# Hybrid decoder layer on eight cores: three-operand forms on VectorE, another order in the opening, and the decode rows' down-projection in column tiles

## The chip, the cores and the metric

One Trainium2 chip, all eight NeuronCores, one launch, no exchange between the cores. Each core takes one of the eight prompts (2048 tokens) and 16 of the 128 decode tokens. The metric is the device time of the slowest core in microseconds (us). The profile shows one execution, on its slowest core (core 7) where nothing else is said; other cores of the same execution are named. Engines: PE is TensorE (PEld its weight loads), DVE is VectorE, ACT is ScalarE, POOL is GpSimd, SP is SyncE, which issues most DMAs.

## The reference

Cut to what matters (`D_MODEL` 1024, `D_FF` 2816, 32 groups of 16 channels with 64 complex states each):

```python
def _s5_mixer(u, h0_re, h0_im, a_re, a_im, log_dt, b_re, b_im, c_re, c_im, d_skip, w_glu):
    a = lax.complex(a_re, a_im); dt_a = jnp.exp(log_dt)[:, None] * a
    a_bar = jnp.exp(dt_a)
    b_bar = ((a_bar - 1.0) / a)[:, :, None] * lax.complex(b_re, b_im)
    bu = jnp.einsum('gph,nlgh->nlgp', b_bar, u)
    _, h = lax.associative_scan(_lin_rec_op, (a_seq, bu), axis=1)
    h = h + jnp.exp(steps * dt_a)[None] * h0[:, None]
    y = jnp.real(jnp.einsum('ghp,nlgp->nlgh', lax.complex(c_re, c_im), h)) + d_skip * u
    y = jax.nn.gelu(y); y = y * jax.nn.sigmoid(y @ w_glu)
    return y, h[:, -1].real, h[:, -1].imag

def _layer(x, ...):                       # once for the prompt, once for the decode rows
    proj = _rmsnorm(x, norm_mix_g) @ w_in
    u, v = proj[..., :512], proj[..., 512:]
    y_s5 = _s5_mixer(u, ...)              # heads with a state
    y_pool = _pool_mixer(v, ...)          # trailing means over 2/4/8/16 tokens, minus the token
    x = x + concat([y_s5, y_pool]) @ w_out
    hup = _rmsnorm(x, norm_ffn_g) @ ffn_w_up
    conv = ffn_conv_b + sum(ffn_conv_w[k] * seq[:, k:k + l] for k in range(3))
    x = x + (jax.nn.gelu(conv[..., :D_FF]) * conv[..., D_FF:]) @ ffn_w_down
    return x                              # then a final RMSNorm
```

## The kernel before, in words

The program is written by hand as one instruction stream per engine; the order of the code is the order of the engine, and named semaphores (`s_...`) tie the streams together.

**Stages.** The prompt is cut into four blocks of 512 tokens (`b` = 0 to 3). For a block: normalise the rows (`square1`, `inv1`, `normed1`), transpose them on PE (`norm1_tr`, L558), project with `w_in` (`in_proj`, L576; the first block at L666), copy `u` and `v` out of PSUM (`evac_in`). `u` goes to DRAM and back in another layout (`u_out`, `u_in` on SP: the scratch `um`, then the tile `u8`, in block 1 `u8b`). PE makes chunk states (`chunk_states`, L591), DVE rotates them with the tables `tabc` and `tabs`, runs two scans (L1312, L1314) and rotates back into `Hb` (L1325 to L1336). PE adds the part within a chunk (`within_chunks`, L608 and L609) and the part from the states (`from_states`, L621). ACT applies gelu (`gelu_y`, L910), and the result goes to DRAM and back (`y_out`, `y_in`: scratch `ym`, then tile `yg`). Then come the gate (`gate_proj`, L637), the output projection (`out_proj`, L649), the residual and the second norm. After the blocks, 44 up-projection units (`up`, L804) run with taps on DVE and a product on POOL, and at the end the down-projection (L843): 17 row tiles in the order of the list `DT`, each with 22 slices of depth times two halves of 512 columns, 44 matmuls, into one of four PSUM bank pairs (`DB`). Behind each tile DVE adds the residual (L1459), ACT squares (L1111), POOL takes the inverse root (L1473, L1475), DVE scales (L1463) and SP stores. The tile `"s"` holds the core's 16 decode rows: its stationary operand `actS` has 16 columns instead of 128, and it stands second to last in `DT`.

**The opening.** Before block 0 the tables are made. DVE computes `G0` (L1178 to L1181), then `Gp` (L1187 to L1190) and `C8` (L1220 to L1227). POOL waits for `G0` (`s_g0`), makes the angles `tang` and `tred` (L1493 to L1504), from which ACT makes `tabs` and `tabc`; then POOL makes `Dkh` and `Dkl` (L1509, L1511, from the small input `dk`), `rdec` (L1513, L1516), issues the loads of `pool_w` and `w_glu`, and takes the inverse roots for row tiles 4 to 11 (`inv1`). ACT normalises tiles 4 and 5 (L868) and then copies the transposed `Gp` to `B8` (L981, four pieces). PE makes the short kernel `k` (L689) after the second piece of `B8` frees its banks; ACT and DVE turn it into `KB` (L985; L1236, with `Dkl`), which goes to DRAM and comes back as `T8s`, and ACT (L995) and POOL (L1536) copy that into `T8m` for `within_chunks`. DVE then makes the trailing sums of block 0 (`pool_sums`, L1196 to L1203, and `pool_less`, L1211 to L1217) and goes to block 0's rotation (L1288). POOL loads `w_out` in two halves (L1533, L1541); the second waits, besides others, until `u8b` of block 1 has landed (`s_u8`).

**Order around the change.** DVE, ACT and POOL each work strictly in the order of the code, so an instruction that waits holds everything behind it on its engine. PE matmuls may name a place in the array (`tile_position`): the chunk states use column halves (64 columns each), the decode rows' readout (L771, L772) column quarters (32 each).

Of the kernel before, what the change touches and what calls it, by code (L numbers as in the profile page):

```python
# [11 lines left out]
ALU = mybir.AluOpType  # L12
# [7 lines left out]
NS = 16  # L20
# [32 lines left out]
def build_program():  # L53
# [98 lines left out]
    pt1 = sb("pt1", [128, NQ, T8, 16], F32, W_)  # L152
# [202 lines left out]

    DT = list(range(15)) + ["s", 15]

# [190 lines left out]
    def _(e):  # L548
# [278 lines left out]
        for j, t in enumerate(DT):  # L827
            if j >= 4:
                e.wait_ge(s_xd2, j - 3)
            else:  # L830
                e.wait_ge(*freed[j])
            if t == 8:
                e.wait_ge(s_prod, 2 * NF)
            if t == "s" or t == 15:
                e.wait_ge(s_ax, 2)
            o = bank(DB[j % 4], 2)
            for k in range(NF):
                if j == 0:
                    e.wait_ge(s_prod, unit[(k, 0)] + 1)
                a = actS[:, k, :] if t == "s" else actT[:, k, t * 128:(t + 1) * 128]  # L840
                for h in range(2):
                    oo = o[0:NS, h * 512:(h + 1) * 512] if t == "s" else o[:, h * 512:(h + 1) * 512]
                    ins = e.matmul(oo, lhsT=a, rhs=w_dn[:, k, h * 512:(h + 1) * 512], start=(k == 0), stop=(k == NF - 1))  # L843
            ins.then_inc(s_dn)

    @block.scalar
    def _(e):
# [267 lines left out]
    def _(e):  # L1115
        o = Order()
        TT = e.tensor_tensor
        TS = e.tensor_scalar
        STT = e.scalar_tensor_tensor
        bc = lambda a, n: a.unsqueeze(2).broadcast_to([128, NQ, n])  # L1120
        smv = lambda i: sm[:, i, :]
# [55 lines left out]
        for i, (xa, ya, op) in enumerate(((Bre, Bim, ALU.subtract), (Bim, Bre, ALU.add))):  # L1177
            TT(out=pg1[:], in0=bc(smv(WR), 16), in1=xa, op=ALU.mult).then_inc(o.up(s_v))  # L1178
            TT(out=pg2[:], in0=bc(smv(WI_), 16), in1=ya, op=ALU.mult).then_inc(o.up(s_v))
            e.wait_ge(*o.last)  # L1180
            TT(out=G0[:, i], in0=pg1[:], in1=pg2[:], op=op).then_inc(o.up(s_g0))  # L1181
            e.wait_ge(*o.last)
# [3 lines left out]
        for i, (xa, ya, op) in enumerate(((0, 1, ALU.subtract), (1, 0, ALU.add))):  # L1186
            TT(out=pt1[:], in0=pw(PR, 9), in1=wb(G0[:, xa]), op=ALU.mult).then_inc(o.up(s_v))  # L1187
            TT(out=pt2[:], in0=pw(PI, 9), in1=wb(G0[:, ya]), op=ALU.mult).then_inc(o.up(s_v))
            e.wait_ge(*o.last)
            TT(out=f4(Gp[:, i]), in0=f4(pt1[:]), in1=f4(pt2[:]), op=op).then_inc(o.up(s_g))  # L1190
            e.wait_ge(*o.last)
# [91 lines left out]
        for b in range(NBLK):  # L1283
# [183 lines left out]
    def _(e):  # L1467
# [9 lines left out]
        def inv1(n, m=1):  # L1477
            inv_rms(n, x1rows(n), s_sq1, n + m, s_ra1, s_rs1, m)
# [26 lines left out]
        e.wait_ge(s_ptab, 6)  # L1505

        e.wait_ge(s_dk, 16)
        e.wait_ge(s_rs1, 4)
        e.tensor_copy(out=Dkh[96:128, :], in_=Dk[96:128, :]).then_inc(s_dkl)  # L1509
        e.wait_ge(s_dkl, 1)  # L1510
        e.tensor_tensor(out=Dkl[96:128, :], in0=Dk[96:128, :], in1=Dkh[96:128, :], op=ALU.subtract).then_inc(s_dkl)  # L1511
        e.wait_ge(s_dkl, 2)
# [162 lines left out]
```

## Time and profile before

| what | value |
|---|---|
| time, median of 3 runs | 752.32 us (749.55 to 755.28) |
| time of the profiled execution | 753.7 us |
| its span, first to last instruction of the slowest core | 752.7 us |
| spans of the eight cores | 739.8 to 752.7 us |
| PE busy | 670.9 us (89%) |
| DVE busy | 490.6 us (65%) |
| ACT busy | 324.9 us (43%) |
| POOL busy | 212.1 us (28%) |
| chain that ended last, by engine | PE 75%, DVE 10%, POOL 5% |
| chain that ended last, largest lines | L804 40%, L843 21%, L649 5% |

A timeline row reads: start in us, length in us, engine, line, operation, output <- inputs, shapes, count, and in brackets the idle time of the engine before it with what ended that. A row of the chain reads: start, length, what. The 1.0 us between the span and the time of the profiled execution lies outside its instructions.

### The profile page before, as it was taken

The numbers are of one execution on the slowest core, as the hardware profiler recorded it, in microseconds if no ns is written. First come the engines' busy times: TensorE is split into PE (matmuls) and PEld (weight loads), VectorE is DVE, ScalarE is ACT, GpSimd is POOL, SyncE is SP. The second block draws the span as 40 slices with busy tenths as digits, with TensorE's granted clock in tenths as the row PEclk, the third lists the DMA queues.
The fourth block names the chain that finished last, engine by engine and source line by source line (L and its number), as shares of the span: only waits on it lengthen the run. The fifth ranks groups of instructions, "written<-read, shape, count | busy, mean of one in ns | idle before, by whom it ended". The sixth has DMA issues, their size and how long they took to land.

```text
span 752.7 us, 12018 instructions; the slowest of 8 cores (739.8 to 752.7 us)
## 1 busy us (share of the span) xinstructions
PE 670.9 (89%) x4464; PEld 324.6 (43%) x4464; DVE 490.6 (65%) x462; ACT 324.9 (43%) x422; POOL 212.1 (28%) x203
## 2 busy tenths in 40 slices
PE   0657768989788898999999999999999999999995
PEld 0324434545443444444444444444444444444442
DVE  5997986789996565677767777776777632222222
ACT  5959564543624534444454454444444111111111
POOL 2892110110222131643444433334333100000000
PEclk9986888999998999999999999999999999999998
DMA  8927575293763420653353341131110653333210
GB/s 247 340 57 196 125 155 195 86 263 106 197 173 110 148 112 1 113 103 66 57 96 73 57 84 29 30 56 29 29 29 0 203 164 111 106 113 121 86 59 32
DMA packets 35241, 81.97 MB, mean 109 GB/s; under 512 B 4976, under 2 KB 15072, under 8 KB 35152
## 3 DMA queue, kind: packets, MB, share of 16 engines
q1 hardware_dynamic: 26592, 61.11, 25.7%
q0 software_dynamic: 8592, 20.09, 15.5%
q8 instruction: 36, 0.59, 0.3%
q14 instruction: 21, 0.17, 0.1%
HBM read 79.12 MB, written 22.96 MB: 136 GB/s over the span
## 4 chain that ended last, share of the span: by engine, by line
PE 75%; DVE 10%; POOL 5%; issue 4%; DMA 2%; ACT 2%; SPq 1%; DVEq 0%; POOLq 0%; ACTq 0%
PE ps L804 40%; PE ps L843 21%; PE ps L649 5%; PE ps L576 2%; PE ps L637 2%; DVE sb_x L1246 1%; POOL sb_rstd L1475 1%; DMA ym<-sb_yg 1%; POOL sb_tred L1500 1%; DMA sb_s5p<-s5p 1%; PE ps L785 1%; DMA sb_yg<-ym 1%; DVE sb_tB L1312 1%; SPq L420 1%; PE ps L621 1%
## 5 line engine op out<-in xcount | busy, mean ns | idle before, releaser
L804 PE MATMUL ps<-sb_h,sb_w_up 128*128 128x512 bf16 x1408 | 315.6, 379 | 3.4 <-DVE sb_cvt L1270 3.4
L1076 ACT ACTIVATE sb_cvt<-ps,sb_vecs 128x1024 f32<-128x1024 f32 (+1 forms) x88 | 106.0, 1204 | 167.1 <-PE ps L806 90.5
L804 PEld LDWEIGHTS ps<-sb_h,sb_w_up 128*128 128x128 bf16 x1408 | 112.7, 97 | 129.3 <-issue 5.0
L1268 DVE SCALAR_TENSOR_TENSOR sb_cvt<-ps,sb_vecs,sb_cvt 128x1023 f32<-128x1023 f32 (+1 forms) x88 | 112.8, 1282 | 83.1 <-ACT sb_cvt L1076 83.1
L1569 POOL TENSOR_TENSOR sb_actT<-sb_cvt 128x1024 bf16<-128x1024 f32 (+1 forms) x44 | 103.6, 2354 | 204.0 <-DVE sb_cvt L1270 186.1
L843 PE MATMUL ps<-sb_w_dn,sb_actT 128*128 128x512 bf16 x704 | 152.3, 379 | 0.0
L1270 DVE SCALAR_TENSOR_TENSOR sb_cvt<-ps,sb_vecs,sb_cvt 128x1022 f32<-128x1022 f32 x88 | 112.8, 1282 | 10.3 <-DVE sb_cvt L1268 1.4
L843 PEld LDWEIGHTS ps<-sb_w_dn,sb_actT 128*128 128x128 bf16 x704 | 68.8, 98 | 83.1 <-issue 0.4
L1473 POOL TENSOR_SCALAR sb_stae<-sb_stat 128x1 f32<-128x1 f32 (+2 forms) x43 | 15.5, 360 | 291.4 <-ACT sb_yo L1111 143.0
L1111 ACT ACTIVATE sb_yo<-sb_xd 128x1024 f32<-128x1024 f32 (+1 forms) x17 | 18.0, 1057 | 130.3 <-DVE sb_xd L1459 130.3
L1459 DVE TENSOR_TENSOR sb_xd<-sb_xd,ps 128x1024 f32<-128x1024 f32 (+1 forms) x17 | 20.7, 1220 | 64.9 <-PE ps L843 64.9
L806 PE MATMUL ps<-sb_h,sb_w_up 128*128 128x20 bf16 x352 | 61.6, 175 | 0.0
L649 PE MATMUL ps<-sb_w_out,sb_hM 128*128 128x512 bf16 x256 | 56.6, 379 | 4.7 <-DVE sb_x L1246 2.4
L806 PEld LDWEIGHTS ps<-sb_h,sb_w_up 128*128 128x128 bf16 x352 | 33.9, 96 | 42.6 <-issue 1.1
L1463 DVE SCALAR_TENSOR_TENSOR sb_yo<-sb_xd,sb_rstd,sb_g3B 128x1024 f32<-128x1024 f32 (+1 forms) x17 | 21.8, 1284 | 44.8 <-POOL sb_rstd L1475 44.8
L576 PE MATMUL ps<-sb_hT,sb_w_in 128*128 128x512 bf16 x192 | 44.1, 390 | 3.7 <-ACT sb_hT L875 1.4
L1084 ACT ACTIVATE sb_cvt<-sb_cvt 128x1024 f32<-128x1024 f32 (+1 forms) x44 | 46.2, 1051 | 0.0
L649 PEld LDWEIGHTS ps<-sb_w_out,sb_hM 128*128 128x128 bf16 x256 | 24.6, 98 | 34.2 <-issue 5.6
L1475 POOL TENSOR_TENSOR sb_rstd<-sb_stae,sb_mhalf 128x1 f32<-128x1 f32 (+2 forms) x43 | 33.3, 774 | 6.4
L576 PEld LDWEIGHTS ps<-sb_hT,sb_w_in 128*128 128x128 bf16 x192 | 18.8, 100 | 27.0 <-issue 6.7
L924 ACT ACTIVATE sb_xn<-sb_x 128x1024 bf16<-128x1024 f32 x16 | 17.0, 1063 | 30.3 <-DVE sb_x L1246 30.3
L1246 DVE SCALAR_TENSOR_TENSOR sb_x<-ps,sb_x 128x1024 f32<-128x1024 f32 x16 | 19.5, 1221 | 11.9 <-PE ps L649 11.9
(226 smaller groups left out, 620.8 us busy)
## 6 DMA issues: line engine op xcount, KB each, us to landing
sb_x<-x SPq DMA_DIRECT2D x22, 512.0 KB, 8.1
sb_w_up<-w_up POOLq DMA_DIRECT2D x22, 512.0 KB, 5.2
x<-sb_x SPq DMA_DIRECT2D x16, 512.0 KB, 4.2
sb_xd<-x SPq DMA_DIRECT2D x16, 512.0 KB, 5.2
y<-sb_yo SPq DMA_DIRECT2D x16, 512.0 KB, 3.6
sb_w_dn<-w_down POOLq DMA_DIRECT2D x22, 256.0 KB, 6.6
sb_stg<-w_in SPq DMA_DIRECT2D x8, 512.0 KB, 13.5
sb_x1b<-x SPq DMA_DIRECT2D x6, 512.0 KB, 8.4
```

The source lines that it names most:

```text
L576: ins = e.matmul(rb(("i", b, m)), lhsT=w_in[:, k, m * 128:(m + 1) * 128], rhs=hT[:, k, :], start=(k == 0), stop=(k == 7))
L649: ins = e.matmul(o[:, h * 512:(h + 1) * 512], lhsT=hM[:, k, t * 128:(t + 1) * 128], rhs=w_out[:, k, h * 512:(h + 1) * 512], start=(k == 0) ...
L804: ins = e.matmul(o[:, i * 512:(i + 1) * 512], lhsT=w, rhs=h2[2 * u + i][:, k, 0:512], start=(k == 0), stop=(k == 7))
L806: ins = e.matmul(bank(6 + f % 2)[:, gv * 32:gv * 32 + TL], lhsT=w, rhs=h2[3][:, k, BT - 2:BT + 2 + NS], start=(k == 0), stop=(k == 7))
L843: ins = e.matmul(oo, lhsT=a, rhs=w_dn[:, k, h * 512:(h + 1) * 512], start=(k == 0), stop=(k == NF - 1))
L1076: e.activation(out=cvt[:, n % 2, gv, 0:1024 - c0], in_=bank(2 * pair(h), 2)[:, c0:1024], func=AF.Identity, scale=cw(ch, 2), bias=cb(ch)).t ...
L1084: e.activation(out=cvt[:, n % 2, 0, 0:w], in_=cvt[:, n % 2, 0, 0:w], func=AF.Gelu).then_inc(s_gelu)
L1246: STT(out=x2[t][:], in0=rb2(("op", b, t)), scalar=0.5, in1=x2[t][:], op0=ALU.mult, op1=ALU.add).then_inc(o.up(s_xadd))
L1268: STT(out=c1, in0=p1, scalar=cw(ch, 1), in1=c1, op0=ALU.mult, op1=ALU.add).then_inc(o.up(s_v))
L1270: STT(out=c2, in0=p2, scalar=cw(ch, 0), in1=c2, op0=ALU.mult, op1=ALU.add).then_inc(o.up(s_tap))
L1475: e.tensor_tensor(out=rstd[0:r, c:c + m], in0=stae[0:r, c:c + m], in1=mhalf[0:r, 0:1].broadcast_to([r, m]), op=ALU.pow).then_inc(done, m)
L1569: e.tensor_tensor(out=actT[:, f, 1024 * u:1024 * u + w], in0=cvt[:, n % 2, 0, 0:w], in1=cvt[:, n % 2, 1, 0:w], op=ALU.mult).then_inc(s_prod)
```

## The change

Five things. (1) On DVE, 41 operations of two f32 tensors that were `tensor_tensor` become `scalar_tensor_tensor` with a scalar of 1.0 (helper `T3`: `(in0 * 1.0) op in1`): six for `G0`, two for `Gp`, one for `C8`, and in every block the two sums before the scans and the six operations after them, 8 per block. The rows print the helper's line. (2) On POOL, `Dkh` and `Dkl` move ahead of the wait for `G0`, and `inv1(4, 2)` and `inv1(6, 2)` move ahead of the loads of `pool_w` and `w_glu`. (3) On ACT, the normalising of tile 5 moves between the second and third piece of `B8`; on DVE, `pool_sums(0)` moves ahead of the wait for `k` and of `KB`. (4) The second half of `w_out` no longer waits for `u8b`. (5) In the down-projection, tile `"s"` moves from place 15 to place 8 of `DT`; its 22 slices of depth go to four column tiles of 32 in turn (`c = k % 4`), so four partial sums stand in four groups of partitions, and DVE adds them with three more additions, each followed by a wait.

```diff
-    DT = list(range(15)) + ["s", 15]
+    DT = list(range(8)) + ["s"] + list(range(8, 16))
...
             o = bank(DB[j % 4], 2)
+            if t == "s":
+
+                for k in range(NF):
+                    c = k % 4
+                    for h in range(2):
+                        ins = e.matmul(o[32 * c:32 * c + NS, h * 512:(h + 1) * 512], lhsT=actS[:, k, :], rhs=w_dn[:, k, h * 512:(h + 1) * 512],
+                                       start=(k < 4), stop=(k >= NF - 4), tile_position=(0, 32 * c))
+                ins.then_inc(s_dn)
+                continue
...
         evac_in(0, range(8))
         normed1(4)
-        normed1(5)
         for c in range(4):
+            if c == 2:
+                normed1(5)
             e.wait_ge(s_gtr, c + 1)
...
+        T3 = lambda out, in0, in1, op: e.scalar_tensor_tensor(out=out, in0=in0, scalar=1.0, in1=in1, op0=ALU.mult, op1=op)
...
-            TT(out=f4(Gp[:, i]), in0=f4(pt1[:]), in1=f4(pt2[:]), op=op).then_inc(o.up(s_g))
+            T3(out=f4(Gp[:, i]), in0=f4(pt1[:]), in1=f4(pt2[:]), op=op).then_inc(o.up(s_g))
...
         e.wait_ge(s_zero, 5)
+        pool_sums(0)
 
         e.wait_ge(s_kmm, 1)
         e.wait_ge(s_dkl, 2)
...
         TT(out=KB[96:128], in0=kb, in1=Dkl[96:128, :].rearrange("p (q a h) -> p q a h", q=NQ, a=2), op=ALU.add).then_inc(o.up(s_kd))
-        pool_sums(0)
...
-            TT(out=A1, in0=A1, in1=B1, op=ALU.add).then_inc(o.up(s_v))
-            TT(out=C1, in0=C1, in1=D1, op=ALU.subtract).then_inc(o.up(s_v))
+            T3(out=A1, in0=A1, in1=B1, op=ALU.add).then_inc(o.up(s_v))
+            T3(out=C1, in0=C1, in1=D1, op=ALU.subtract).then_inc(o.up(s_v))
...
+            if t == "s":
+                for c in range(1, 4):
+                    TT(out=xd[j % 4][0:r, :], in0=xd[j % 4][0:r, :], in1=bank(DB[j % 4], 2)[32 * c:32 * c + r, :], op=ALU.add).then_inc(o.up(s_v))
+                    e.wait_ge(*o.last)
             TT(out=xd[j % 4][0:r, :], in0=xd[j % 4][0:r, :], in1=bank(DB[j % 4], 2)[0:r, :], op=ALU.add).then_inc(o.up(s_xd2))
...
         inv1(0, 2)
         inv1(2, 2)
+
+        e.wait_ge(s_dk, 16)
+        e.wait_ge(s_rs1, 4)
+        e.tensor_copy(out=Dkh[96:128, :], in_=Dk[96:128, :]).then_inc(s_dkl)
+        e.wait_ge(s_dkl, 1)
+        e.tensor_tensor(out=Dkl[96:128, :], in0=Dk[96:128, :], in1=Dkh[96:128, :], op=ALU.subtract).then_inc(s_dkl)
+        e.wait_ge(s_dkl, 2)
 
         e.wait_ge(s_g0, 2)
...
         e.memset(Hb[:, :, :, 0], 0.0)
+        inv1(4, 2)
+        inv1(6, 2)
         e.wait_ge(s_wic, 8)
...
-        for n in range(4, 12, 2):
+        for n in range(8, 12, 2):
             inv1(n, 2)
...
         e.wait_ge(s_t8a, 1)
-        e.wait_ge(s_u8, 32)
         e.dma_start(out=w_out[:, 4:8, :], in_=k3(w_out_d)[:, 4:8, :]).then_inc(s_wout, 16)
```

On POOL in the opening the rows before are these, from the last operation on the angles to the inverse roots of tiles 4 and 5 (`sb_stae`, `sb_rstd`):

```order
L1504 TENSOR_SCALAR sb_tred<-sb_tred 128x1024
L1509 CAST sb_Dkh<-sb_Dk 32x512
L1511 TENSOR_TENSOR sb_Dkl<-sb_Dk,sb_Dkh 32x512
L1513 MEMSET sb_rdec 128x1040
L1516 COPY sb_rdec<-sb_PRm 128x16x64
L1517 MEMSET sb_Hb 128x32
L1519 MEMSET sb_v_sb 128x4x16
L1520 DMA sb_pool_w<-pool_w 128x4x128
L1521 DMA sb_w_glu<-w_glu 128x4x512
L1473 TENSOR_SCALAR sb_stae<-sb_stat 128x2
L1475 TENSOR_TENSOR sb_rstd<-sb_stae,sb_mhalf 128x2
```

and of the changed kernel, from `Dkl` to the same inverse roots:

```order
L1508 TENSOR_TENSOR sb_Dkl<-sb_Dk,sb_Dkh 32x512
L1514 TENSOR_SCALAR sb_sm<-sb_sm 128x16
L1517 TENSOR_TENSOR sb_tang<-sb_sm,sb_vecs 128x1024
L1519 TENSOR_SCALAR sb_tred<-sb_tang 128x1024
L1521 TENSOR_SCALAR sb_tred<-sb_tred 128x1024
L1523 TENSOR_TENSOR sb_tred<-sb_tred,sb_tang 128x1024
L1525 TENSOR_SCALAR sb_tred<-sb_tred 128x1024
L1527 MEMSET sb_rdec 128x1040
L1530 COPY sb_rdec<-sb_PRm 128x16x64
L1531 MEMSET sb_Hb 128x32
L1487 TENSOR_SCALAR sb_stae<-sb_stat 128x2
L1489 TENSOR_TENSOR sb_rstd<-sb_stae,sb_mhalf 128x2
```

The pair for `Dk` left the place between the angles and `rdec`, and the inverse roots come before the memset of `v_sb` and the two loads.

On DVE, behind `C8`, the rows before are these (`sb_PW` small copies, `sb_KB` the short kernel, `sb_T_101` the trailing sums):

```order
L1230 COPY sb_PW<-sb_PI 128x16
L1236 TENSOR_TENSOR sb_KB<-ps,sb_Dkl 32x512
L1196 TENSOR_TENSOR sb_T_101<-sb_v_sb 128x512
L1200 SCALAR_TENSOR_TENSOR sb_T_101<-sb_v_sb 128x512 x3
L1203 COPY sb_wsum<-sb_T_101 128x4
L1211 SCALAR_TENSOR_TENSOR sb_pooled<-sb_T_101,sb_v_sb 128x496 x4
```

and of the changed kernel:

```order
L1240 COPY sb_PW<-sb_PI 128x16
L1206 TENSOR_TENSOR sb_T_101<-sb_v_sb 128x512
L1210 SCALAR_TENSOR_TENSOR sb_T_101<-sb_v_sb 128x512 x3
L1213 COPY sb_wsum<-sb_T_101 128x4
L1247 TENSOR_TENSOR sb_KB<-ps,sb_Dkl 32x512
L1221 SCALAR_TENSOR_TENSOR sb_pooled<-sb_T_101,sb_v_sb 128x496 x4
```

`KB` moved behind the five operations of the trailing sums.

## Rows read from the trace of the kernel before

**Rows 1.** Spans and mean granted clock of two of the eight cores.

```profile
core 0: 739.8 us, clock 0.977
...
core 7: 752.7 us, clock 0.963
```

**Rows 2.** The chain that ended last, in order of time, core 7.

```profile
99.88 6.45 DMA ym<-sb_yg
106.45 4.75 DMA sb_yg<-ym
...
582.52 161.68 PE ps L843 x748
```

**Rows 3.** Timeline of ACT, core 7: opening and end of block 0.

```profile
55.78 2.19 ACT L868 ACTIVATE sb_xn<-sb_x,sb_rstd 128x1024 bf16<-128x1024 f32 x2 [6.60 <-POOL sb_rstd L1475]
...
89.73 1.15 ACT L868 ACTIVATE sb_xn<-sb_xh,sb_rstd 128x1024 bf16<-128x1024 f32 x1
92.79 1.28 ACT L910 ACT_TABLE_LOAD   x1 [1.91 <-PE ps L621]
```

**Rows 4.** Timeline of POOL, core 7: opening and block 0.

```profile
21.84 0.28 POOL L1493 TENSOR_SCALAR sb_sm<-sb_sm 128x16 f32<-128x16 f32 x1 [3.42 <-DVE sb_G L1181]
...
42.13 2.35 POOL L1509 CAST sb_Dkh<-sb_Dk 32x512 bf16<-32x512 f32 x1 [0.26 <-POOL sb_tred L1504]
44.63 3.01 POOL L1511 TENSOR_TENSOR sb_Dkl<-sb_Dk,sb_Dkh 32x512 f32<-32x512 f32 x1
...
53.07 2.56 POOL L1475 TENSOR_TENSOR sb_rstd<-sb_stae,sb_mhalf 128x2 f32<-128x2 f32 x1
55.71 1.87 POOL L1473 TENSOR_SCALAR sb_stae<-sb_stat 128x2 f32<-128x2 f32 x1
...
91.49 0.75 POOL L1541 DMA_DIRECT2D sb_w_out<-w_out  x1 [13.77 <-DMA sb_u8b<-um]
```

**Rows 5.** Timeline of DVE, core 7: opening and block 0.

```profile
34.33 2.28 DVE L1188 TENSOR_TENSOR sb_pt<-sb_PI,sb_G 128x2048 f32<-128x2048 f32 x1
36.71 4.26 DVE L1190 TENSOR_TENSOR sb_Gp<-sb_pt,sb_pt 128x2048 bf16<-128x2048 f32 x1
...
55.21 2.29 DVE L1227 SCALAR_TENSOR_TENSOR sb_C<-sb_pt,sb_pt 128x2048 bf16<-128x2048 f32 x1 [0.17 <-DVE sb_pt L1221]
...
57.69 0.17 DVE L1230 COPY sb_PW<-sb_PI 128x16 f32<-128x16 f32 x1
61.56 0.70 DVE L1236 TENSOR_TENSOR sb_KB<-ps,sb_Dkl 32x512 bf16<-32x512 f32 x1 [3.71 <-PE ps L689]
...
69.87 1.23 DVE L1288 TENSOR_TENSOR sb_tA<-ps,sb_tabc 128x1024 f32<-128x1024 f32 x1
...
74.66 2.98 DVE L1302 TENSOR_TENSOR sb_tA<-sb_tA,sb_tB 128x1024 f32<-128x1024 f32 x1
```

**Rows 6.** Timeline of PE, core 7: matmuls in column tiles.

```profile
63.13 1.92 PE L591 MATMUL ps<-sb_u,sb_B 128*64 128x64 bf16 x64
...
98.43 1.20 PE L591 MATMUL ps<-sb_u8b,sb_B 128*64 128x64 bf16 x64
...
153.97 0.20 PE L771 MATMUL ps<-sb_HbS,sb_Ccb 128*32 128x16 bf16 x4
154.00 0.19 PE L772 MATMUL ps<-sb_HbS,sb_Ccb 128*32 128x16 bf16 x4
```

**Rows 7.** The chain on core 0 of the same execution, same stage.

```profile
97.75 4.93 DMA ym<-sb_yg
...
102.80 3.67 DMA sb_yg<-ym
```

**Rows 8.** Windows, core 0: stretch, busy us per engine, granted PE clock, DMA share, GB/s.

```profile
106.70:110.32 3.62, 3.62 (x22) 1.72 (x23) 3.41 (x5) 1.75 (x3) 0.00 (x0) 1.00 1.03 415
```

**Rows 9.** Windows, core 7: the same gate projection, and the stretch ahead of it.

```profile
111.44:117.92 6.48, 6.48 (x22) 2.38 (x23) 2.27 (x2) 1.75 (x3) 0.00 (x0) 0.55 0.99 338
106.60:111.40 4.80, 0.05 (x1) 0.00 (x0) 4.59 (x6) 1.88 (x4) 1.38 (x1) 0.90 0.65 179
```

More of the change, by code:

```diff
@@ L839, in _ @@
                     e.wait_ge(s_prod, unit[(k, 0)] + 1)
-                a = actS[:, k, :] if t == "s" else actT[:, k, t * 128:(t + 1) * 128]
                 for h in range(2):
-                    oo = o[0:NS, h * 512:(h + 1) * 512] if t == "s" else o[:, h * 512:(h + 1) * 512]
-                    ins = e.matmul(oo, lhsT=a, rhs=w_dn[:, k, h * 512:(h + 1) * 512], start=(k == 0), stop=(k == NF - 1))
+                    ins = e.matmul(o[:, h * 512:(h + 1) * 512], lhsT=actT[:, k, t * 128:(t + 1) * 128], rhs=w_dn[:, k, h * 512:(h + 1) * 512], start=(k == 0), stop=(k == NF - 1))
             ins.then_inc(s_dn)
@@ L1177, in _ @@
         for i, (xa, ya, op) in enumerate(((Bre, Bim, ALU.subtract), (Bim, Bre, ALU.add))):
-            TT(out=pg1[:], in0=bc(smv(WR), 16), in1=xa, op=ALU.mult).then_inc(o.up(s_v))
-            TT(out=pg2[:], in0=bc(smv(WI_), 16), in1=ya, op=ALU.mult).then_inc(o.up(s_v))
+            T3(out=pg1[:], in0=bc(smv(WR), 16), in1=xa, op=ALU.mult).then_inc(o.up(s_v))
+            T3(out=pg2[:], in0=bc(smv(WI_), 16), in1=ya, op=ALU.mult).then_inc(o.up(s_v))
             e.wait_ge(*o.last)
-            TT(out=G0[:, i], in0=pg1[:], in1=pg2[:], op=op).then_inc(o.up(s_g0))
+            T3(out=G0[:, i], in0=pg1[:], in1=pg2[:], op=op).then_inc(o.up(s_g0))
             e.wait_ge(*o.last)
@@ L1223, in _ @@
             if ri == 0:
-                TT(out=f4(C8[:, 0]), in0=f4(pt1[:]), in1=f4(pt2[:]), op=ALU.subtract).then_inc(o.up(s_cc))
+                T3(out=f4(C8[:, 0]), in0=f4(pt1[:]), in1=f4(pt2[:]), op=ALU.subtract).then_inc(o.up(s_cc))
             else:
@@ L1323, in _ @@
             e.wait_ge(s_scan, o.n[s_scan])
-            TT(out=C1, in0=B1, in1=tabc[:], op=ALU.mult).then_inc(o.up(s_v))
-            TT(out=D1, in0=A1, in1=tabs[:], op=ALU.mult).then_inc(o.up(s_v))
+            T3(out=C1, in0=B1, in1=tabc[:], op=ALU.mult).then_inc(o.up(s_v))
+            T3(out=D1, in0=A1, in1=tabs[:], op=ALU.mult).then_inc(o.up(s_v))
             e.wait_ge(*o.last)
-            TT(out=Hb[:, 0, :, 1:CH + 1], in0=C1, in1=D1, op=ALU.subtract).then_inc(o.up(s_hb))
+            T3(out=Hb[:, 0, :, 1:CH + 1], in0=C1, in1=D1, op=ALU.subtract).then_inc(o.up(s_hb))
             TT(out=HL[:, 0], in0=tC[:, :, CH], in1=tD[:, :, CH - 1], op=ALU.subtract).then_inc(o.up(s_hl))
@@ L1332, in _ @@
             e.wait_ge(s_hl, o.n[s_hl])
-            TT(out=C1, in0=B1, in1=tabs[:], op=ALU.mult).then_inc(o.up(s_v))
-            TT(out=D1, in0=A1, in1=tabc[:], op=ALU.mult).then_inc(o.up(s_v))
+            T3(out=C1, in0=B1, in1=tabs[:], op=ALU.mult).then_inc(o.up(s_v))
+            T3(out=D1, in0=A1, in1=tabc[:], op=ALU.mult).then_inc(o.up(s_v))
             e.wait_ge(*o.last)
-            TT(out=Hb[:, 1, :, 1:CH + 1], in0=C1, in1=D1, op=ALU.add).then_inc(o.up(s_hb))
+            T3(out=Hb[:, 1, :, 1:CH + 1], in0=C1, in1=D1, op=ALU.add).then_inc(o.up(s_hb))
             TT(out=HL[:, 1], in0=tC[:, :, CH], in1=tD[:, :, CH - 1], op=ALU.add).then_inc(o.up(s_hl))
@@ L1505, in _ @@
         e.wait_ge(s_ptab, 6)
[L1507 to L1512, printed above, removed]
         e.memset(rdec[:], 0.0).then_inc(s_zero)
```

## The prediction

> **What bounds the kernel now.** I read the spans of the cores first, then the chain in order of time, then the timelines of ACT, POOL and DVE over the first 112 us, then core 0 beside core 7. The spans show that the time belongs to core 7 alone: core 0 does the same work 12.9 us sooner [rows 1]. The chain shows one unbroken piece of PE at the end, 748 down-projection matmuls in 161.68 us, 0.216 us each, with no wait inside [rows 2]; whatever PE is spared there comes off the time. Ahead of it stand the up-projection, bound by PE and untouched by the change, and the opening with block 0, where the chain runs through POOL, ACT, DVE and DRAM in turn. Three waits there matter. DVE is free at 57.86 us (57.69 + 0.17), then waits 3.71 us for PE's short kernel `k` [rows 5]; PE waits for `B8`, and ACT is late with `B8` because it sat 6.60 us until POOL gave the inverse roots of tiles 4 and 5 [rows 3]. POOL is late because the `Dk` pair (2.35 and 3.01 us) stands ahead of those roots [rows 4]. Then gelu's result goes to DRAM and back: 6.45 + 4.75 us on core 7 [rows 2], 4.93 + 3.67 us on core 0 [rows 7]. And PE, with 0.05 us of work in the 4.80 us ahead of it, does the gate projection at a granted clock of 0.55 in 6.48 us [rows 9]; on core 0 it ran at 1.00 and took 3.62 us [rows 8].
>
> **The change part by part.**
>
> *Down-projection of the decode rows.* Before, its 44 matmuls of 512 columns cost 44 x 0.216 = 9.5 us of PE. After, four column tiles share them. That column tiles run at the same time is in the trace: 64 chunk-state matmuls of 64 columns in two halves take 1.20 us, 0.20 of it the length of the last one, so 16 ns each [rows 6], while 64 columns cost 0.216 x 64 / 512 = 27 ns in the down-projection. The new code sends two matmuls to one tile in a row before it goes to the next. If PE held strictly to that order, only two tiles could overlap and the 44 would take half, 4.75 us. The decode readout was written in the same manner, two to each of four tiles in turn (L771, L772), and there four L771 start together and then four L772 [rows 6]: a matmul that waits for its tile doesn't hold up the next tile. So I take four at once: 11 x 0.216 = 2.4, with 0.2 to get in and out 2.6 us, and a gain of 6.9 us. The bounds: 0 if the tiles queue, 6.9 if they don't; I take the upper end because the readout rows are the nearest in form. Those readout matmuls have 16 columns and not 512, so four full streams at once are seen in no row; that is the doubt.
>
> The Trainium skill (TensorE: Matmul & The Clock Gate, Part 3: Packing small matmuls) gives 2.38 times for three column tiles of 512 columns. By that factor the decode tile would cost 9.5 / 2.38 = 4.0 us, an estimate, and the gain would be 5.5 us. No run here shows three tiles.
>
> The tile's move to place 8 costs nothing: `actS` is long ready (place 4 already waits for DVE's loop behind it). DVE's three further additions at about 1.2 us each stand behind 9.5 us of PE per tile, and the bank is wanted again only four tiles later. The tail behind the last tile stays.
>
> *`Dk` pair, inverse roots, `normed1(5)`, `KB`.* POOL idles 3.42 us ahead of the angles [rows 4]; the pair moves there. As recorded it is 5.36 us, so the angles come 0 to 1.9 us later; I take 1.0, since the recorded lengths hold waits behind DVE's 2048-element operations and DVE has only short ones at 19 to 22 us. Cover for that 1.0: it delays `u`'s way through DRAM and the chunk states (end 65.05 [rows 6]), which DVE reads at 69.87 [rows 5]; DVE will want them at about 66.2, so they are just in time, and if the delay is the whole 1.9, 0.8 us of the gain is lost. The roots of tiles 4 and 5 lose the pair and two DMA issues ahead of them and come some 5 us sooner, so `k` is ready before DVE has made the trailing sums. The wait of 3.71 us on DVE goes. What is late next: `KB` itself, 0.7 us later than before, which delays `T8m`; PE reads that only after the projection of block 1, so nothing. `normed1(5)` behind two pieces of `B8` has PE's transposes of pieces 3 and 4 to hide it.
>
> How much of the 3.7 us reaches the chain? Block 0's states end 3.7 us sooner, but gelu stands on ACT behind the normalising that ends at 90.88, and began at 92.79 [rows 3]. So 1.9 us passes, the rest only if the projection of block 1 also moves. Bounds 0 and 3.7; I take 1.9.
>
> *Second half of `w_out`.* POOL waited 13.77 us for `u8b` and then issued 1 MB at 91.49, into gelu's trip through DRAM [rows 4]. Now it is issued some 14 us sooner and is gone, or nearly, when that trip begins. Core 7's trip legs (11.20 us) should fall to core 0's (8.60): 2.6 us. Bounds 0 and 2.6, as core 0 had that load in its trip too. The price is that `u`'s trip of block 1 now shares the queues; its data is wanted only behind block 0's pooling matmuls, at 98.43 [rows 6].
>
> *Clock.* If `yg` comes by about 106, as the sum of the two terms above says (111.2 - 1.9 - 2.6), PE goes from the projection into the gate with no gap, and the gate costs 3.62 and not 6.48: 2.9 us, bounds 0 and 2.9.
>
> *Three-operand forms.* `C8`'s second half was in this form before: 2.29 us, beside 2.28 for an undisturbed `tensor_tensor` of the same size and type [rows 5]. So nothing, undisturbed. Some of the 41 were stretched by POOL: `Gp` 4.26, a sum of block 0 2.98 where L1288 of the same size takes 1.23 [rows 5], 3.7 us in the two. Whether the new form is held up by a long POOL operation shows nowhere; that it holds POOL up does: POOL's 1.87 us row begins under `C8` and ends 0.08 us after it [rows 4]. I take 0, bounds 3.7 gained and 2 lost.
>
> *Sum* for the profiled execution on core 7: 753.7 - 6.9 - 1.9 - 2.6 - 2.9 = **739.4 us**. That execution stands 1.4 us above the median of the runs. A core such as core 0 would gain only 6.9 + 1.9 and end at 731 us, so core 7's kind stays the slowest.
>
> **Rivals.**
>
> *The opening gives nothing.* For it: the gain must pass through ACT, two DRAM trips and a clock step, each able to absorb it, and the 1 MB is only moved onto another trip. Against: core 0's lead behind the gate projection, 7.6 us (117.92 - 110.32 [rows 8, 9]), is kept and grows to 12.9 by the end [rows 1]. Only the decode tile is left: 753.7 - 6.9 = 746.8.
>
> *The column tiles give half or nothing.* For it: the pair order and streams of 512 columns. Against: the readout rows. Half: 741.6; nothing: 746.3.
>
> *The three-operand form is never held up by POOL.* Then up to 3.7 us more on DVE, of which perhaps 2 pass: 737. Against: it takes both inputs from SBUF as the old form does.
>
> *Slower: the three-operand form runs at half rate.* Place: DVE, block 0 and the rotations of all blocks. Price: twice the 2.28 us per 2048 elements, so 1.1 us more for 1024, 9 us for the eight of a block. Block 0's eight are all on the chain (9), of the other three blocks' 27 us perhaps half: 739.4 + 9 + 13 = 761. It decides once an operation of 1024 elements takes over 2 us. Against it: `C8`'s 2.29 us.
>
> The Trainium skill (Vector Engine (DVE) Microarchitecture Reference, Points that are easy to get wrong) states just this: with two SBUF sources that are not bf16 this form halves its throughput. By that rule the time would be 761; the trace disagrees, with 2.29 us against 2.28.
>
> **How the numbers follow.** Forecast 0.58, within 733 to 744. Opening nothing 0.16, column tiles half or nothing 0.15, never held up 0.06, half rate 0.03; 0.02 for what I don't see. A measurement of this kernel can tell about 1% from no change, so faster means below 744.8. That holds for 0.95 of the forecast, a third of the first rival (some of the opening is kept), two thirds of the second, all of the third: 0.55 + 0.05 + 0.10 + 0.06 = 0.76. Slower is the half rate and the unseen: 0.04. The rest, 0.20, is within 1%. The range runs from 731 (all cores as core 0) to 748 (decode tile alone, with a little lost elsewhere).
>
> **What would show it.** Right: the decode matmuls start about 54 ns apart and the tile takes under 3 us; `KB` has no wait on PE before it; gelu's table load begins near 91; `yg` lands near 106 and the gate runs at a granted clock of 1.00 on core 7. Wrong: the decode matmuls start 108 or 216 ns apart; `B8` still waits; the gate still begins after 110; an operation of the helper's line lasts over 2 us with POOL idle.

## The result, and the profile after

Before, the median is 750.93 us (four runs, 749.00 to 755.28); after, 741.53 us (four runs, 740.64 to 742.11). The ratio is 0.9866, with a 95% interval of 0.9818 to 0.9913: 1.3% faster, and at least 0.9% by the interval. All ratios below leave disturbed runs out on both sides, and so do the medians given with them.

The cores of the profiled execution (742.11 us), with those that answer to [rows 1]:

```profile
core 0: 733.2 us, clock 0.972
core 1: 741.1 us, clock 0.961
...
core 7: 740.4 us, clock 0.965
```

The slowest is now core 1, 11.6 us below core 7 of before. Core 0, the fastest in both, gained 6.6 us, a little less than the 6.9 us that the decode tile gives by itself (next rows). The chain that ended last on core 1, in order of time (start us, us, what), beside [rows 2]:

```profile
86.94 7.42 DMA um<-sb_uJ
...
578.19 75.99 PE ps L850 x352
654.18 2.69 PE ps L842 x44
656.87 76.09 PE ps L850 x352
```

The down-projection took 161.68 us and takes 75.99 + 2.69 + 76.09 = 154.77, so 6.9 us went there. It began at 582.52 and begins at 578.19: only 4.3 us come from everything ahead of it (and 0.4 from the tail behind it). The first row is new: the chain now runs through `um`, block 1's `u` on its way to DRAM.

ACT of core 1, beside [rows 3] (start us, us, line, operation, tiles; in brackets the idle time before it and what ended it):

```profile
51.15 1.15 ACT L875 ACTIVATE sb_xn<-sb_x,sb_rstd 128x1024 bf16<-128x1024 f32 x1 [1.28 <-POOL sb_rstd L1489]
...
73.19 1.91 ACT L1003 ACTIVATE sb_T8m<-sb_T8s 128x2048 bf16<-128x2048 bf16 x1 [2.85 <-DMA sb_T8s<-kd]
75.00 2.04 ACT L896 ACTIVATE sb_uJ<-ps 128x512 bf16<-128x512 f32 x4
...
94.48 1.28 ACT L917 ACT_TABLE_LOAD   x1 [4.90 <-DMA um<-sb_uJ]
```

The wait for the inverse roots fell from 6.60 to 1.28 us. But gelu's table load did not move from 92.79 towards 91: it begins at 94.48, and waits 4.90 us for `um` to land.

POOL of core 1, beside [rows 4], and DVE, beside [rows 5]:

```profile
20.11 0.90 POOL L1506 CAST sb_Dkh<-sb_Dk 32x512 bf16<-32x512 f32 x1 [1.90 <-DMA sb_Dk<-dk]
21.15 1.16 POOL L1508 TENSOR_TENSOR sb_Dkl<-sb_Dk,sb_Dkh 32x512 f32<-32x512 f32 x1
22.81 0.28 POOL L1514 TENSOR_SCALAR sb_sm<-sb_sm 128x16 f32<-128x16 f32 x1 [0.50 <-DVE sb_G L1129]
...
56.54 0.77 POOL L1537 DMA_DIRECT2D sb_w_glu<-w_glu  x1
...
73.23 1.88 POOL L1552 COPY sb_T8m<-sb_T8s 128x2048 bf16<-128x2048 bf16 x1 [0.89 <-DMA sb_T8s<-kd]
...
77.27 0.75 POOL L1556 DMA_DIRECT2D sb_w_out<-w_out  x1
```

```profile
37.68 4.26 DVE L1129 SCALAR_TENSOR_TENSOR sb_Gp<-sb_pt,sb_pt 128x2048 bf16<-128x2048 f32 x1
...
48.13 2.29 DVE L1129 SCALAR_TENSOR_TENSOR sb_C<-sb_pt,sb_pt 128x2048 bf16<-128x2048 f32 x1
...
62.31 0.70 DVE L1247 TENSOR_TENSOR sb_KB<-ps,sb_Dkl 32x512 bf16<-32x512 f32 x1
...
66.11 1.23 DVE L1298 TENSOR_TENSOR sb_tA<-ps,sb_tabc 128x1024 f32<-128x1024 f32 x1
...
70.90 1.24 DVE L1129 SCALAR_TENSOR_TENSOR sb_tA<-sb_tA,sb_tB 128x1024 f32<-128x1024 f32 x1
...
73.44 3.85 DVE L1322 TENSOR_TENSOR_SCAN sb_tB<-sb_rdec,sb_tA 128x1040 f32<-128x1040 f32 x1 [0.17 <-DVE sb_tC L1129]
77.40 2.33 DVE L1324 TENSOR_TENSOR_SCAN sb_tA<-sb_rdec,sb_tC 128x1040 f32<-128x1040 f32 x1
```

The `Dk` pair costs 2.2 us where it stands now, and the angles begin at 22.81 and not 21.84. `KB` has no wait in front of it, and the rotation begins 3.8 us sooner (66.11, 69.87 before). `Gp` is stretched to the same 4.26 us in the new form. The sum of block 0 takes 1.24 us where it took 2.98; but POOL's copy of `T8m` (73.23 to 75.11) now falls on the scan, 3.85 us where the one behind it takes 2.33. So the loss to POOL moved to a later operation, and 1.5 us of it stayed.

SP's queue before, on core 7, then SP's queue and PE of the changed kernel on core 1:

```profile
78.28 5.86 SPq L403 DMA_DIRECT2D um<-sb_uJ  x8
87.69 0.34 SPq L411 DMA_DIRECT2D sb_u8b<-um  x1
94.76 5.79 SPq L420 DMA_DIRECT2D ym<-sb_yg  x8
106.45 0.33 SPq L428 DMA_DIRECT2D sb_yg<-ym  x1
```

```profile
77.13 11.53 SPq L403 DMA_DIRECT2D um<-sb_uJ  x8
94.48 0.33 SPq L411 DMA_DIRECT2D sb_u8b<-um  x1
96.45 5.17 SPq L420 DMA_DIRECT2D ym<-sb_yg  x8
103.42 0.33 SPq L428 DMA_DIRECT2D sb_yg<-ym  x1
```

```profile
98.90 0.58 PE L629 MATMUL ps<-sb_pooled,sb_pool_w 128*128 128x512 bf16 x1 [7.21 <-ACT sb_hT L882]
...
102.19 7.29 PE L576 MATMUL ps<-sb_hT,sb_w_in 128*128 128x512 bf16 x32
```

From the first store of block 1's `u` to the issue of its load back (which waits for the last store) are 17.35 us (77.13 to 94.48), where core 7 before took 9.41 (78.28 to 87.69): the second MB of `w_out` is now issued 0.14 us after that first store. ACT stands at gelu until that last store has landed, so `hT` of block 2's last two tiles is late, and PE idles 7.21 us ahead of the pooling of block 0. Gelu's own trip, from the first store of `ym` to the issue of the load back, fell from 11.69 us to 6.97. The gate follows the projection of block 2 without a gap, from 109.31. Its window, beside [rows 9], and core 7's:

```profile
109.31:112.92 3.61, 3.61 (x23) 1.72 (x22) 3.50 (x4) 2.34 (x4) 0.00 (x0) 1.00 1.04 293
```

```profile
110.92:114.53 3.61, 3.61 (x23) 1.72 (x22) 3.40 (x5) 2.34 (x4) 0.00 (x0) 1.00 1.03 330
```

The gate runs at a granted clock of 1.00, the upper level (2.4 GHz), in 3.61 us, with PE at work up to its start. Core 7 before needed 6.48 us at 0.55, nearly all at the lower level (1.2 GHz), after PE had stood for 4.75 of 4.80 us [rows 9].

### The profile page after: what moved, and what is told of

Read it like the earlier page. It is cut to its first block, busy times and chain, and to the rows that moved or that the text cites. A ratio compares the mean times of both kernels' runs of the same rounds, so it can differ in the third digit from the quotient of the medians.

```text
span 741.1 us, 12023 instructions; the slowest of 8 cores (733.2 to 741.1 us)
## 1 busy us (share of the span) xinstructions
PE 662.3 (89%) x4464; PEld 321.4 (43%) x4464; DVE 493.8 (67%) x465; ACT 324.1 (44%) x422; POOL 212.4 (29%) x203
## 4 chain that ended last, share of the span: by engine, by line
PE 77%; DVE 12%; issue 4%; ACT 2%; DMA 2%; SPq 1%; POOL 1%; DVEq 0%; ACTq 0%; POOLq 0%
PE ps L804 41%; PE ps L850 21%; PE ps L649 5%; PE ps L576 4%; PE ps L637 2%; DVE sb_x L1256 1%; SPq L403 1%; DMA um<-sb_uJ 1%; DVE sb_Gp L1129 1%; DVE sb_pt L1198 1%; DMA sb_s5p<-s5p 1%; DVE sb_pt L1231 1%; DVE sb_pt L1230 1%; DVE sb_pt L1197 1%; PE ps L785 1%
```

## The experiments

The theory after the result: the decode tile gives its full 6.8 us; the reordered opening is used up at gelu, which waits for `um` of block 1, and `um` is held up by the early megabyte of `w_out`. The rival: the trip is as long with any order, and the 3 us beyond the decode tile came from the opening.

The expectations name runs by their number (e1, e2 and so on); each is introduced with it below.

**Column tiles.** The decode tile alone, put into the kernel before (e4; the matmuls and additions as in the change):

```diff
-    DT = list(range(15)) + ["s", 15]
+    DT = list(range(8)) + ["s"] + list(range(8, 16))
...
```

> The kernel before with the decode tile's down-projection in column tiles at place 8 and nothing else. Theory A (the decode tile alone gives 6.8 us, all on the end of the path): 750.9 - 6.8 = 744.1, and the tile takes 2.7 us. Rival (part of it is given back at the tail, where the last tile's store and norm wait for something that the place change moved): 745.5 to 748.

Ratio 0.9906 (0.9869 to 0.9943), median 744.21 us: as expected for the full 6.8 us, though the interval allows 4 to 10. Nothing is lost at the tail: the span ends 8.1 us behind the last down-projection matmul in the changed kernel (656.87 + 76.09 to 741.1) and 8.5 before (582.52 + 161.68 to 752.7). Then the order of the matmuls (e7), and three tiles (e8), in the changed kernel, one run each:

```diff
-                for k in range(NF):
-                    c = k % 4
-                    for h in range(2):
+                for h in range(2):
+                    for k in range(NF):
+                        c = k % 4
```

> The changed kernel with the decode tile's matmuls in the order half, then piece, so that no two in a row go to the same column tile. Theory A (a matmul that waits for its tile doesn't hold up the next tile): 2.6 to 2.7 us as in the changed kernel. Rival (the pair order costs a start per tile): 2.4 to 2.5 us.

```diff
-                    c = k % 4
+                    c = k % 3
...
```

> The changed kernel with three column tiles in place of four for the decode tile. Theory A (tiles run side by side in full): the longest of three has 16 of the 44 matmuls, 16 x 0.216 = 3.5 us, 3.6 to 3.7 with the start and the end. Rival (side by side tiles hold each other up, by a factor of 2.38 for three): 4.0 us.

The chain of the first, then of the second, at the decode tile:

```profile
655.16 2.69 PE ps L842 x44
```

```profile
655.68 3.55 PE ps L842 x44
```

2.69 us in either order, and e7's rival of 2.4 to 2.5 is out: two matmuls in a row to one tile don't hold up the next tile. Three tiles take 3.55 us. The longest of three tiles has 16 matmuls (22 pieces, 8 of them there): 16 x 0.216 = 3.46. The longest of four has 12: 2.59. Both stand 0.1 us under the measured time, so tiles of 512 columns run fully side by side. From 9.5 us the decode tile shrinks by a factor of 2.68 with three column tiles and of 3.53 with four. The Trainium skill (TensorE: Matmul & The Clock Gate, Part 3: Packing small matmuls) gives 2.38 for three; the measurement is above it.

**The form.** All helper calls back to the two-operand form (e3):

```diff
-        T3 = lambda out, in0, in1, op: e.scalar_tensor_tensor(out=out, in0=in0, scalar=1.0, in1=in1, op0=ALU.mult, op1=op)
+        T3 = TT
```

> The changed kernel with all 41 three-operand forms of the helper turned back to tensor_tensor, same operands. Theory A (the form costs and gains nothing, with POOL idle or busy): 741.5, within 1 us; the Gp operations 2.94 and 4.26 us in this form too. Rival (the new form is less held up by POOL): Gp and the operations of block 0 longer in this form, time 743 to 745. Rival (the new form is slower): 739 to 740.

Ratio 0.9872 (0.9844 to 0.9901), as the changed kernel's 0.9866. DVE on core 4, the slowest of its profile, shows the same stretch:

```profile
29.00 2.94 DVE L1200 TENSOR_TENSOR sb_Gp<-sb_pt,sb_pt 128x2048 bf16<-128x2048 f32 x1
...
37.29 4.27 DVE L1200 TENSOR_TENSOR sb_Gp<-sb_pt,sb_pt 128x2048 bf16<-128x2048 f32 x1
```

So the form costs nothing and gains nothing that these runs can tell, whether POOL works beside it or not. The Trainium skill (SBUF — State Buffer, Who interferes with whom) says that a VectorE instruction with two SBUF inputs contends with a GpSimd instruction that reads SBUF, and that the shape of the operation doesn't decide who is held; 4.26 and 4.27 us in the two forms agree.

**Where the second half of `w_out` goes.** First out of both trips, behind the inverse root of the decode tile (e1, and the same kernel once more as e11):

```diff
-        e.dma_start(out=w_out[:, 4:8, :], in_=k3(w_out_d)[:, 4:8, :]).then_inc(s_wout, 16)
         inv1(SAMP1)
+        e.dma_start(out=w_out[:, 4:8, :], in_=k3(w_out_d)[:, 4:8, :]).then_inc(s_wout, 16)
```

> The changed kernel, with the second half of w_out issued on POOL behind the inverse root of the decode tile, some 15 to 20 us later. Theory A (the early second half lengthens block 1's u trip, and gelu's wait for that trip holds ACT and through it PE's projection of block 2): u_out of block 1 lands by about 88 and not 94.4, gelu's table load begins near 89.6 without the wait of 4.90 us on um, PE's projection of block 2 starts near 97.5 and not 102.2, the gate still runs at full clock, and the time is 736 to 738, 4 to 5 us below the changed kernel's 741.5. Theory B (the trip is lengthened by the other loads and the other cores, whatever w_out does): u_out lands after 92, time 741, within 1 us of the changed kernel.

> e1 once more, beside the other two on one chip. Theory A (e1's gain is the kernel's and not the chip's): ratio to the kernel before 0.980 to 0.984, 736.5 to 739.5, below the early issue with the old opening by 4 to 6 us. Rival (e1 was a good draw): 0.985 to 0.988.

Ratios 0.9816 (0.9777 to 0.9854) and, on another chip, 0.9837 (0.9811 to 0.9862); medians 737.40 and 738.44 us. Of the first, SP, ACT and PE on its slowest core, core 4:

```profile
75.14 5.67 SPq L403 DMA_DIRECT2D um<-sb_uJ  x8
85.13 0.33 SPq L411 DMA_DIRECT2D sb_u8b<-um  x1
```

```profile
88.46 1.28 ACT L917 ACT_TABLE_LOAD   x1 [0.73 <-PE ps L621]
```

```profile
96.47 6.86 PE L576 MATMUL ps<-sb_hT,sb_w_in 128*128 128x512 bf16 x31 [0.24 <-issue]
103.17 3.62 PE L637 MATMUL ps<-sb_yg,sb_w_glu 128*128 128x512 bf16 x16
```

`u`'s trip is back to 9.99 us. Gelu no longer waits for `um` but for PE, which waits for DVE's states. The projection of block 2 starts 5.7 us sooner than on core 1 of the changed kernel. Theory A holds. Then the old wait put back (e2):

```diff
+        e.wait_ge(s_u8, 32)
         e.dma_start(out=w_out[:, 4:8, :], in_=k3(w_out_d)[:, 4:8, :]).then_inc(s_wout, 16)
```

> The changed kernel with the old wait for block 1's u8 put back ahead of the second half of w_out, so that it is issued into gelu's trip as before the change. Theory A: u trip of block 1 short as in e1, gelu near 89.6, but the ym and yg legs long again (about 11 us on the slowest core): yg at about 104.5, close to the end of the projection of block 2 at 104.6, so little is lost to it: 737 to 739. Theory B: gelu late as in the changed kernel, then the long trip: 743 to 745, worse than the changed kernel.

Ratio 0.9902 (0.9872 to 0.9932), median 745.15 us: outside theory A's numbers, and at the edge of theory B's, though not for B's reason, since no core's gelu waits for `um`. Gelu was early on seven cores (87.32 to 90.38), but its own trip was long on all eight (10.5 to 14.0 us), and five of them ran the gate below full clock. On core 1, the slowest, gelu itself was late: its table load came at 92.89, behind ACT's work for block 2. Its chain, and the window of its gate:

```profile
101.88 5.03 DMA ym<-sb_yg
...
107.03 4.67 DMA sb_yg<-ym
```

```profile
111.94:117.14 5.20, 5.20 (x22) 2.11 (x23) 2.08 (x2) 1.75 (x3) 0.00 (x0) 0.69 0.99 355
```

SP needs 7.73 us for the eight stores there (5.17 in the changed kernel), and the gate runs at 0.69. I had priced the two legs of the chain and not the stores ahead of them. With both `w_out` halves moved out of the way (e9):

```diff
-        e.dma_start(out=w_out[:, 0:4, :], in_=k3(w_out_d)[:, 0:4, :]).then_inc(s_wout, 16)
 ...
         inv1(SAMP1)
+        e.dma_start(out=w_out[:, 0:4, :], in_=k3(w_out_d)[:, 0:4, :]).then_inc(s_wout, 16)
```

> e1 with the first half of w_out moved too, so that both halves are issued behind the inverse root of the decode tile, near 97. Theory A (the first half, issued near 71, holds up the T8s trip and u's trip of block 1 on the cores that are late, and is worth moving as well): T8s lands by 71 on every core, u_out of block 1 by 84, and the time is 735 to 737, at most 2 us below e1. Rival on the other side (2 MB issued at 97 are not landed when the output projection of block 0 wants them at 121 to 125; one MB took 13 to 18 us there in e1): the output projection waits, 739 to 744.

Ratio 0.9890 (0.9869 to 0.9910): the rival. On core 1 the output projection of block 0 stands for the weights:

```profile
127.73 2.72 PE L649 MATMUL ps<-sb_w_out,sb_hM 128*128 128x512 bf16 x6 [4.92 <-DMA sb_w_out<-w_out]
```

Theory A was right about the length of the trip: `u`'s took 7.1 to 7.4 us on every core, against 10.0 to 12.7 in e1. But no gate began sooner for it (102.25 to 107.48; in e1 101.21 to 105.60), so in e1 that trip no longer sets the pace.

**The opening.** The old order of the opening and the old operand forms, with the decode tile in column tiles, and `w_out` first as early as in the changed kernel (e10), then as late as above (e5):

```diff
-        e.wait_ge(s_u8, 32)
         e.dma_start(out=w_out[:, 4:8, :], in_=k3(w_out_d)[:, 4:8, :]).then_inc(s_wout, 16)
```

> The kernel before with the decode tile in column tiles and the second half of w_out issued without its wait for u8, as in the changed kernel; the opening's order as before. Theory A (the early 1 MB lengthens u's trip of block 1 in this order too, and gelu waits for it, but gelu's own trip is short): gelu ends at 97 to 99, the gate runs at full clock from 109 to 111 on the late cores, 742 to 744, between e4 (744.2) and e5 (740.8), and about the changed kernel's time: the reordered opening gave nothing. Rival (the reordered opening gave the changed kernel its 3 us): 744 to 747, not below e4.

```diff
-        e.wait_ge(s_u8, 32)
-        e.dma_start(out=w_out[:, 4:8, :], in_=k3(w_out_d)[:, 4:8, :]).then_inc(s_wout, 16)
         inv1(SAMP1)
+        e.dma_start(out=w_out[:, 4:8, :], in_=k3(w_out_d)[:, 4:8, :]).then_inc(s_wout, 16)
```

> The kernel before with the decode tile in column tiles and the second half of w_out as late as in e1, but the old order of GpSimd, ScalarE and VectorE in the opening and the old operand forms: e1 without the reordered opening. Theory A (with the 1 MB out of both DRAM trips, PE's projection of block 2 binds and every core runs the gate at full clock, and the reordered opening then passes its 3.7 us on): block 0's gelu near 95 as before, gate from about 106.5 on every core, 740.5 to 742, some 4 us above e1's 737.4. Rival (the opening's gain is lost anyway, and all of e1's comes from where w_out goes): 736.5 to 738.5, the same as e1.

Ratios 0.9888 (0.9873 to 0.9903) and 0.9834 (0.9803 to 0.9865). ACT of the first, on its slowest core, shows the changed kernel's wait without the changed kernel's opening:

```profile
94.99 1.28 ACT L917 ACT_TABLE_LOAD   x1 [4.45 <-DMA um<-sb_uJ]
```

All of them have the column tiles, so they make a table, ratios to the kernel before:

| second half of `w_out` | old opening | new opening |
|---|---|---|
| into gelu's trip (old wait) | 0.9906 | 0.9902 |
| early, into block 1's `u` trip | 0.9888 | 0.9866; 0.9872 with the old form |
| behind both | 0.9834 | 0.9816, 0.9837 |

From the first row to the last the ratio falls by 0.65 to 0.9%, and the intervals of those rows don't overlap; the middle row overlaps the first. Across, the rows differ by 0.2% at most, within the intervals. So where the megabyte is issued decides, once it is behind both trips. The reordered opening by itself can't be told from nothing, but neither from the 1.9 us (0.25%) that were forecast for it. In the last row, where nothing of `w_out` is in the way, I expected it to show. There e5's median, 740.82 us, lies in its theory A's range, but the kernel before took 754.0 us on that chip and 751.9 on e1's; the ratio says the rival. That row stays open.

The traces show why the middle row gains so little. Over the eight cores of each profiled execution (a trip counts from its first store to the issue of its load):

| second half of `w_out` | runs | `u`'s trip of block 1, us | gelu's trip, us | cores with the gate below full clock |
|---|---|---|---|---|
| into gelu's trip | before, e4, e2 | 7.4 to 11.9 | 9.1 to 14.6 | 4, 5, 5 |
| early | e10, changed kernel, e3 | 13.3 to 18.4 | 6.8 to 7.2 | none |
| behind both | e5, e1, e11 | 7.8 to 12.7 | 6.8 to 8.2 | none |

In either opening the early issue shortens gelu's trip, and no core's gate falls below full clock. It also lengthens `u`'s trip, for which gelu then waits: on five cores in e10, on all eight in the changed kernel. With the late issue the last core began its gate at 108.04 in the old opening, and at 105.60 and 109.16 in two executions with the new one.

**What still holds the opening.** Two tries on the kernel with the late `w_out`. ScalarE copies both halves of `T8m`, so that POOL's copy doesn't fall on DVE (e6):

```diff
+        for g in range(2):
+            e.activation(out=T8m[:, g::2], in_=T8s[:, :, g::2, :].rearrange("p j g h -> p g j h"), func=AF.Copy).then_inc(s_t8a)
...
```

> e1 with ScalarE copying both halves of T8m, so that GpSimd's copy no longer falls on VectorE's states of block 0. Theory A (VectorE is the one that sets gelu in e1, and the collision costs 2 us): the sum or scan that took 3.2 to 3.8 us goes back to 1.2 or 2.3, states of block 0 end near 84, but ScalarE has 1.9 us more ahead of u's evacuation, so gelu moves by 0.5 us at most: 736.5 to 737.5. Rival (ScalarE has the slack, and the 2 us pass): 735 to 736. Rival on the other side (u's trip, begun 1.9 us later, now ends last ahead of gelu): 738 to 739.

Ratio 0.9876 (0.9833 to 0.9919), median 743.49 us: slower than all three expectations, though its interval overlaps those of e1 and e11. DVE's states took their 2 us less, but ACT was longer at `T8m` ahead of the evacuation of `u`. On core 5, where the gate began last (111.33):

```profile
76.07 3.71 ACT L1004 ACTIVATE sb_T8m<-sb_T8s 128x2048 bf16<-128x2048 bf16 x2 [4.91 <-DMA sb_T8s<-kd]
```

No core's gelu waits for `um` here. The chain of core 5 runs from the copy and the evacuation behind it to PE's projection of block 1 and so to gelu. So the `T8s` trip is on the path through ACT. It starts from `KB`; so `KB` was put back ahead of the trailing sums (e12):

```diff
-        pool_sums(0)
         e.wait_ge(s_kmm, 1)
...
+        pool_sums(0)
```

> e1 with VectorE's KB back ahead of block 0's trailing sums, as in the kernel before; PE's short kernel is ready by then, so nothing waits. Theory A (the changed kernel's order made KB, and with it T8s's trip, no earlier than before; ScalarE's copy of T8m waits for that trip ahead of u's evacuation of block 1, and so u's trip gained nothing): KB ends near 59 and not 63, T8s is issued 4 us sooner and lands by 67 to 70 on every core, the last u_out of block 1 is issued by 81 on every core, gelu ends by 92, and the time is 734 to 737, ratio 0.977 to 0.981. Rival (T8s lands as late, since its trip is held by the loads beside it, or VectorE's states end last anyway): 737 to 739, as e1.

Ratio 0.9844 (0.9779 to 0.9909), median 739.20 us: no gain, the rival. `KB` was ready and its store issued at 59.04 on core 1 (63.09 in the changed kernel), but that store took longer. So on all eight cores: the store was issued at 56.98 to 59.04 (in e1 61.50 to 63.05), and the load of `T8s` behind it at 63.07 to 65.95 (in e1 63.36 to 66.05). The DMA issues of core 1 in this run, the store and then POOL's load (out<-in, engine, count, KB each, us to landing):

```profile
kd<-sb_KB SPq DMA_DIRECT2D x1, 128.0 KB, 6.6
```

```profile
sb_w_glu<-w_glu POOLq DMA_DIRECT2D x1, 512.0 KB, 8.4
```

On core 1 of the changed kernel that store takes 1.7 us. Here it lands 0.3 us behind `w_glu`, a load of 512 KB that POOL issues at 56.9, and which the change had moved with `pool_w` from 51.69 (core 7 before) to 56.54 (core 1's POOL rows above), behind the inverse roots. That this load holds the store is read from the landing times; a kernel with `w_glu` elsewhere was not run.

No version ran faster, clear of the noise, than the one with the late second half of `w_out`. On the same chip its median is 737.40 us, beside 742.12 for the changed kernel with the two-operand form.

## Why the prediction was right, and where not

The time was forecast at 739.4 and is 741.5, inside the likeliest case; the direction and the largest term were right, and one step was wrong. That the two times lie so close is in part luck: the sum starts from an execution of 753.7, 2.8 us above the median of the four runs. As a gain, 14.3 us were forecast; 11.6 came between the slowest cores of the two profiled executions, and 9.4 between the medians. Of these 9.4 the decode tile's part is shown by itself; the 0.4% between e4 and the changed kernel (0.9906 and 0.9866) is within their intervals and can't be divided among the other parts.

*Decode tile.* Predicted 2.6 us and a gain of 6.9: 2.69 and 6.9, alone 0.9906. The reading of [rows 6] that a matmul waiting for its tile doesn't hold up the next one is confirmed by the two orders. A small slip: 22 pieces in four tiles are 12 matmuls in the longest, not 11. The 44 matmuls start within 2.4 us, some 55 ns apart, as the forecast's sign has it. The half case and the two-at-once case are out.

*Gate at full clock, 2.9 us.* Right: 3.61 us at 1.00 on cores 1 and 7, and on all eight. But it was read from the slow cores alone. Before, four cores (0, 3, 4, 6) had the gate at full clock already, begun at 106.70 to 107.67; now six of the eight begin it after 108, core 3 at 111.03. Which core is late changes from one execution to the next, so this compares the cores as a set: the term holds only for the late ones. For "a core such as core 0" the forecast was 6.9 + 1.9 us and an end at 731; core 0 gained 6.6 and ended at 733.2. And the sign "the gate still begins after 110" came true on core 7 (110.92), at full clock.

*Trip of gelu's result, 2.6 us.* Right in cause: e10, with the wait dropped and the opening as before, has the short trip on all its cores. From the first store to the issue of the load are 7.0 us on core 1 (96.45 to 103.42), 4.7 less than on core 7 before. The load takes 5.0 us and lands near 108.4, not near 106 (the forecast's own sum is 106.7), but it takes no time from the chain any more, since PE is still in the projection of block 2.

*Gelu 1.9 us sooner.* This is the step that failed. "Gelu stands on ACT behind the normalising that ends at 90.88" left out that the function of gelu waits for `um` of block 1 too, since its result lies on `uJ`'s place. Before the change that wait ended unseen, by 87.69, ahead of the normalising. And the price of the early `w_out`, "its data is wanted only behind block 0's pooling matmuls", looked at who reads `u8b`, not at who waits for the stores ahead of it. The table load came at 94.48 in place of 91: the term was 1.9 us won, and gelu came 1.7 us later than the 92.79 of before. It is the first rival's mechanism in part (the megabyte only moved onto another trip), which I had at 0.16; of the 7.4 us predicted ahead of the down-projection, 4.3 came. The gate began 2.1 us sooner (111.44 to 109.31) and not 4.5, and its length fell by the 2.9 predicted.

*`KB` 0.7 us later, "so nothing".* Wrong in the reasoning: I named PE as the reader of `T8m`, but ACT copies it ahead of the evacuation of `u`, in order. On core 1 ACT waits 2.85 us for `T8s` there. The run that moved `KB` back (e12) shows that this alone gives nothing; that other loads hold the trip there is read from the trace, not tested.

*`Dk` pair, states, three-operand form.* Angles 1.0 us later as taken; the pair took 2.2 us where POOL had been idle, and not the 5.36 recorded before; the rotation began at 66.11, forecast 66.2; the form at 0, and both of its rivals are out: the half rate (2.29 us in `C8`) and the one never held up (4.26 in `Gp`).

## What to carry over

Before a wait on a transfer is dropped, list every wait on the semaphores of the transfers that it will now run beside, the engine's in-order neighbours included: here the reader of the data was late anyway, but a writer of the same buffer on another engine was not. When a span is the slowest of eight cores, work out a term for the others as well: one that helps only the late cores leaves the next ones close behind them. A small matmul with 16 rows of output is worth cutting over column tiles in full: here the price was one more addition for each further tile, 3.86 us of DVE for the three, off the chain.

## What the runs showed of the hardware

Four column tiles of 512-column matmuls ran side by side at full rate: 2.69 us for 44 that take 9.5 one after another, in both orders. Two VectorE forms of the same operands took 4.26 and 4.27 us beside GpSimd's work, where the undisturbed form takes 2.29; a scan took 3.85 us in place of 2.33 beside GpSimd's copy. Eight stores of 64 KB took 13.3 to 18.4 us, from the first store to the issue of the load that waits for them, with a 1 MB load issued at most 3.4 us from the first of them, and 7.1 to 12.7 with that load elsewhere. A 128 KB store that took 1.7 us in one run took 6.6 in another, with a 512 KB load issued 2 us before it.
